# Causal mask of the attention heads: added by VectorE instead of by TensorE products

**Profile.** One profiled execution on the slowest core, in us unless ns is written; L12 is line 12 of the kernel. 1 busy time (PEld: TensorE's weight loads), 2 busy tenths in 40 slices (PEclk: granted clock), 3 DMA queues, 4 the chain that ended last, 5 costly groups with the idle time before them and its releaser, 6 DMA issues.

```text
span 1394.9 us, 23291 instructions
## 1 busy us (share of the span) xinstructions
PE 1347.0 (97%) x9836; PEld 1107.9 (79%) x9836; DVE 907.9 (65%) x995; ACT 454.3 (33%) x623; POOL 499.4 (36%) x310
## 2 busy tenths in 40 slices
PE   7999999998999979997999999999999999999997
PEld 6877888876777679996788878888888888888886
DVE  4547844364466534434668789877876796669877
ACT  2133543132434423323312432222222344333430
POOL 0000221141368300100037587866665364445030
PEclk9999999999999999999999999999999999999999
DMA  5111444578447962222222145443445987565662
GB/s 217 46 59 32 137 151 138 150 190 229 140 121 215 264 180 57 51 83 108 90 76 98 70 153 169 167 139 141 166 158 189 328 287 244 184 205 184 197 201 115
DMA packets 144714, 213.81 MB, mean 153 GB/s; under 512 B 79361, under 2 KB 82049, under 8 KB 143969
## 3 DMA queue, kind: packets, MB, share of 16 engines
q1 hardware_dynamic: 144320, 211.26, 47.6%
q10 hardware_dynamic: 288, 1.05, 0.2%
HBM read 137.75 MB, written 66.39 MB: 146 GB/s over the span
## 4 chain that ended last, share of the span: by engine, by line
PE 49%; DVE 2%; POOL 1%; issue 1%; ACT 0%; DVEq 0%; POOLq 0%; ACTq 0%
PE banks L2452 22%; PE banks L2340 17%; PE banks L2252 6%; PE banks L2328 2%; POOL tile_h L3027 1%; PE banks L2301 1%; POOL tile_s L3027 0%; DVE wout_lo L2683 0%; PE banks L2288 0%; DVE first_relu L2819 0%; PE banks L2279 0%; PE banks L2271 0%; PE banks L2263 0%; DVE y_all L2703 0%; DVE y_all L2699 0%
## 5 line engine op out<-in xcount | busy, mean ns | idle before, releaser
L2452 PE MATMUL banks<-stage_b_hi,stage_a_hi 128*128 128x512 f32 x448 | 174.3, 389 | 0.0
L2452 PE MATMUL banks<-stage_b_lo,stage_a_hi 128*128 128x512 f32 x448 | 174.3, 389 | 0.0
L2452 PE MATMUL banks<-stage_b_hi,stage_a_lo 128*128 128x512 f32 x448 | 174.3, 389 | 0.0
L2847 DVE TENSOR_TENSOR stage_a_lo<-stage_a_raw,stage_a_hi 128x1024 fp32r<-128x1024 f32 x56 | 98.2, 1753 | 35.0 <-ACT stage_a_hi L2613 35.0
L2452 PEld LDWEIGHTS banks<-stage_b_hi,stage_a_lo 128*128 128x128 f32 x448 | 84.1, 188 | 17.6
L2452 PEld LDWEIGHTS banks<-stage_b_hi,stage_a_hi 128*128 128x128 f32 x448 | 84.1, 188 | 17.4
L2452 PEld LDWEIGHTS banks<-stage_b_lo,stage_a_hi 128*128 128x128 f32 x448 | 84.1, 188 | 17.3
L2613 ACT ACTIVATE stage_a_hi<-stage_a_raw 128x1024 fp32r<-128x1024 f32 x56 | 59.4, 1061 | 116.6 <-DMA stage_b_raw<-in_w_ffn 94.0
L399 PE MATMUL banks<-xT_hi,win_hi 128*128 128x512 f32 x304 | 96.4, 398 | 0.0
L399 PE MATMUL banks<-xT_lo,win_hi 128*128 128x512 f32 x304 | 93.8, 389 | 0.0
L399 PE MATMUL banks<-xT_hi,win_lo 128*128 128x512 f32 x304 | 93.6, 389 | 0.0
(11 more groups left out here) (415 smaller groups left out, 3619.4 us busy)
## 6 DMA issues: line engine op xcount, KB each, us to landing
stage_b_raw<-in_w_ffn SPq DMA_DIRECT2D x50, 512.0 KB, 5.0
stage_a_raw<-hid_s SPq DMA_DIRECT2D x32, 512.0 KB, 3.9
w_landed<-in_w_ffn SPq DMA_DIRECT2D x30, 512.0 KB, 4.9
hid_s<-tile_s SPq DMA_DIRECT2D x60, 256.0 KB, 4.3
stage_a_raw<-hid_h SPq DMA_DIRECT2D x24, 512.0 KB, 3.9
hid_h<-tile_h SPq DMA_DIRECT2D x42, 256.0 KB, 2.0
win_raw<-in_w_in SPq DMA_DIRECT2D x20, 512.0 KB, 3.5
x_tok<-in_x SPq DMA_DIRECT2D x8, 512.0 KB, 7.2
```

What stands on the lines that cost most here:

```text
L2452: last = nc.tensor.matmul(ps[:, bank, :], s[a][:, j, tok], s[b][:, j, :], start=p == 0 and j == 0 and n == 0, stop=p == NP - 1 and j == 1 ...
L2847: V.tensor_tensor(s["a_lo"][:], s["a_raw"][:], s["a_hi"][:].bitcast(F32), ALU.subtract).then_inc(lo2, 1)
```

**Timings so far.**

- median time: 1403.91 us
- span of the profiled execution: 1394.9 us
- TensorE (PE) busy over the span: 1347.0 us (97%)
- VectorE (DVE) busy: 907.9 us (65%)
- ScalarE (ACT) busy: 454.3 us (33%)
- attention sweeps, 326 to 496 us: mask products in st (L1190): 64, mean 238 ns
- the same: mask products in s_item (L1157): 56, and 8 more for head 0 ahead of the sweeps
- 325 to 497 us (172 us): PE, DVE, ACT busy: 166.33, 85.28, 66.79 us

**Task.**

```python
def causal_block_attention(q, k, v):          # q, k: 96 wide (64 + 32 rotary), v: 64 wide, 8 heads
    def one_block(args):
        q_blk, i = args                       # 128 queries
        s = jnp.einsum('bqhd,bkhd->bhqk', q_blk, k).astype(jnp.float32) * scale
        qpos = i * ATTN_BLOCK + jnp.arange(ATTN_BLOCK)
        s = jnp.where(kpos[None, :] <= qpos[:, None], s, -jnp.inf)
        p = jax.nn.softmax(s, axis=-1).astype(v.dtype)
        return jnp.einsum('bhqk,bkhd->bqhd', p, v)
```

**Modification.** The mask products are gone from s_item and st. In the row maximum of an s_item's last stretch, one VectorE instruction adds a tile of zeros and -1e30 (made by GpSimd) to the scores in PSUM and takes the maximum. Ahead of each exponential VectorE adds the 128x128 mask to the diagonal block in PSUM (mask), and ScalarE now waits for that. VectorE's queue is laid out anew around the masks: each reciprocal comes ahead of the row maxima of its turn. The two tiles that this needs room for are paid with a smaller merge mask (one level of 12 loaded) and a zeros tile of half the width, read twice by each clearing transfer.

```diff
@@ -841,7 +841,7 @@
     solve = mem.at("solve", 82, [P, NB, SB, SB])
     solved = [mem.at(f"solved{c}", kb, [P, SB, SB]) for c, kb in enumerate((18, 34))]
     outer = mem.at("outer", 30, [P, NB, 256])
-    k.own_merge = mem.at("own_merge", 111, [P, 12, CH], I32)
+    k.own_merge = mem.at("own_merge", 111, [P, 1, CH], I32)
     k.eye = mem.at("eye", 114, [P, CH])
     k.mask = mem.at("mask", 114.25, [P, P])
     k.first_tiles = [mem.at(n, 115 + j, [P, RT, CH]) for j, n in enumerate(("inverse_t_0", "inverse_0", "low_t_0"))]
...
@@ -861,12 +861,12 @@
     k.att_out = mem.at("att_out", 191, [P, HALF])
     k.att_hi, k.att_lo = mem.at("att_hi", 193, [P, HALF], F32R), mem.at("att_lo", 195, [P, HALF], F32R)
     causal = mem.at("causal", 1.5, [P, P])
-    causal_r = mem.at("causal_r", 2, [P, P], F32R)
+    later = mem.at("later_keys", 112, [P, HALF])
     ident_r = mem.at("ident_r", 2.5, [P, P], F32R)
     top = mem.at("row_max", 3, [P, TT])
     tops = mem.at("row_max_parts", 3.25, [P, 2, TT])
     top_r = mem.at("neg_row_max_r", 3.125, [P, TT], F32R)
-    zeros = mem.at("zeros", 112, [P, HALF])
+    zeros = mem.at("zeros", 190, [P, HALF // 2])
     own_hi = mem.at("own_hi", 197, [P, HALF], F32R)
     dram = lambda name, shape: nc.dram_tensor(name, shape, F32, kind="Internal").ap()
     nope_d, rope_d, key_d = ([dram(f"{n}_d{j}", [NH * rows, S]) for j in range(2)]
...
@@ -890,6 +890,8 @@
     LATE_TURNS = {0: ("late", None), 1: (None, 7), 2: (6, 5), 3: (4, 3), 4: (2, 1), 5: (0, None), 6: (None, "m")}
     TAKES = [(qt, (0, 1) if qt >= TT // 2 else ((TT - 1 - qt) % 2,)) for qt in S_ORDER] + [("m", (0, 1))]
     BANKS = dict(TAKES)
+    BESIDE = ((7, 6), (5, 4), (3, 2), (1, 0), (None, None), (None, None), (None, None), (None, None))
+    BESIDE_LATE = ((None, None), (None, 7), (6, 5), (4, 3), (2, 1), (0, None), (None, None), (None, None))
     USES = [sum(b in banks for _, banks in TAKES) for b in range(2)]
     FREES = [n - 1 for n in USES]
...
@@ -1008,7 +1011,9 @@
                 leaves(name)
             sp.wait_ge(zeroed, 1)
             for part in clear_parts:
-                sp.dma_start(part, zeros[0:part.shape[0], :]).then_inc(zeros_out, 16)
+                n = part.shape[0]
+                sp.dma_start(part.rearrange("n (a d) -> n a d", a=2),
+                             zeros[0:n, :].rearrange("n (o d) -> n o d", o=1).to_broadcast([n, 2, HALF // 2])).then_inc(zeros_out, 16)
             sp.wait_ge(values_taken, RT)
             for c in range(NB):
                 sp.dma_start(solve[:, c, :, :], blocks(k.low_d, c)).then_inc(solve_in, 16)
...
@@ -1028,7 +1033,7 @@
                         sp.dma_start(dst, src).then_inc(reloaded, 16)
                     for p in range(2):
                         own = slice(64 * p, 64 * p + 64)
-                        sp.dma_start(k.own_merge[own, :, :], t["merge"][own, :, own]).then_inc(small_in, 16)
+                        sp.dma_start(k.own_merge[own, :, :], t["merge"][own, 11:12, own]).then_inc(small_in, 16)
                         sp.dma_start(k.eye[own, :], t["ident"][own, own]).then_inc(small_in, 16)
                     sp.dma_start(k.mask[:], t["chunk_mask"]).then_inc(small_in, 16)
                 if h == 5:
...
@@ -1150,12 +1155,7 @@
                 for n, b in enumerate(BANKS[qt]):
                     take(h, qt, b)
                     keys = slice(n * HALF, min((n + 1) * HALF, (qt + 1) * P))
-                    diag = keys.stop == (qt + 1) * P
-                    width = keys.stop - keys.start
-                    last = mm(ps[:, b, 0:width], q, k_hi[z][0:96, keys], start=True, stop=not diag)
-                    if diag:
-                        last = mm(ps[:, b, width - P:width], causal_r[:], ident_r[:], start=False, stop=True)
-                    last.then_inc(item[b], 1)
+                    mm(ps[:, b, 0:keys.stop - keys.start], q, k_hi[z][0:96, keys], start=True, stop=True).then_inc(item[b], 1)
 
             def m_item(h):
...
@@ -1183,11 +1183,8 @@
                     out = ps[:, T[g][b], lo - b * HALF:HALF]
                     q = slice(lo, (b + 1) * HALF)
                     keys = slice(kt * P, (kt + 1) * P)
-                    diag = lo == kt * P
                     for n, (kk, qq) in enumerate(((k_hi, q_hi), (k_hi, q_lo), (k_lo, q_hi))):
-                        last = mm(out, kk[z][0:97, keys], qq[z][0:97, q], start=n == 0, stop=n == 2 and not diag)
-                    if diag:
-                        last = mm(out[:, 0:P], ident_r[:], causal_r[:], start=False, stop=True)
+                        last = mm(out, kk[z][0:97, keys], qq[z][0:97, q], start=n == 0, stop=n == 2)
                 last.then_inc(st_ready, 1)
 
             def pv(h, kt):
...
@@ -1228,7 +1225,7 @@
 
             for name in FRONT[EARLY:8]:
                 front(name)
-            pe.wait_ge(causal_rr, 2)
+            pe.wait_ge(ident_rr, 1)
             pe.wait_ge(key_ready, 1)
             pe.wait_ge(consts_set, 1)
             for qts, name in (((7, 6), FRONT[8]), ((5, 4), FRONT[9]), ((3, 2, 1, 0), None)):
...
@@ -1296,7 +1293,7 @@
             def sweep(h, more):
                 late = h + 1 in LATE
                 for kt in range(TT):
-                    act.wait_ge(st_ready, TT * h + kt + 1)
+                    act.wait_ge(masked, TT * h + kt + 1)
                     if TT * h + kt >= 3:
                         act.wait_ge(pv_done, TT * h + kt - 2)
                     A_(probs[kt % 3][:, kt * P:S], flat(T[kt % 2])[:, kt * P:S], ACT.Exp, scale=SCALE)\
...
@@ -1370,7 +1367,18 @@
                     for n, b in enumerate(BANKS[qt]):
                         dve.wait_ge(item[b], USES[b] * h + nth(qt, b) + 1)
                         width = min(HALF, (qt + 1) * P - n * HALF)
-                        V.reduce_max(tops[:, n, qt:qt + 1], ps[:, b, 0:width], AX_X).then_inc(a_free[b], 1)
+                        scores, peak = ps[:, b, 0:width], tops[:, n, qt:qt + 1]
+                        if n * HALF + width == (qt + 1) * P:
+                            V.tensor_tensor_reduce(scores, scores, later[:, HALF - width:HALF], 1.0, NEG, ALU.add, ALU.max, peak)\
+                                .then_inc(a_free[b], 1)
+                        else:
+                            V.reduce_max(peak, scores, AX_X).then_inc(a_free[b], 1)
+
+            def mask(h, kt):
+
+                dve.wait_ge(st_ready, TT * h + kt + 1)
+                own = flat(T[kt % 2])[:, kt * P:(kt + 1) * P]
+                V.tensor_tensor(own, own, causal[:], ALU.add).then_inc(masked, 1)
 
             def max_row(h, between=None):
                 for b in range(2):
...
@@ -1400,47 +1408,60 @@
             rotate(0)
             rest(("nope", 0))
             rest(("rope", 0))
-            dve.wait_ge(causal_in, 16)
-            V.tensor_copy(causal_r[:], causal[:]).then_inc(causal_rr, 1)
-            V.tensor_copy(ident_r[:], ident[:]).then_inc(causal_rr, 1)
+            V.tensor_copy(ident_r[:], ident[:]).then_inc(ident_rr, 1)
             step.mark(V.memset(tops[:], NEG))
             step.wait()
+            dve.wait_ge(later_set, 2)
             maxima(0, (7, 6))
             maxima(0, (5, 4))
             rest(("nope", 1))
             maxima(0, (3, 2))
             maxima(0, (1, 0))
             max_row(0, ("key", 1))
+            dve.wait_ge(causal_in, 16)
             for h in range(NH - 1):
-                if h + 1 in LATE:
-                    rest(LATE[h + 1], A)
-                for qts, n in (((7, 6), 0), ((5,), 1), ((4,), 2), ((3, 2), 3), ((1, 0), None)):
-                    maxima(h + 1, qts)
-                    if h == 1 and n == 1:
+                late = h + 1 in LATE
+                for kt, qts in enumerate(BESIDE_LATE if late else BESIDE):
+                    before, after = qts
+                    mask(h, kt)
+                    if late and kt == 0:
+                        rest(LATE[h + 1], A)
+                    if h == 1 and kt == 3:
                         rest(("rope", 1))
-                    if h and n is not None:
-                        invert(h - 1, n)
-                max_row(h + 1)
-            for n in range(4):
-                invert(NH - 2, n)
-
-            def own_leaves():
+                    if h and kt < 4:
+                        invert(h - 1, kt)
+                    if before is not None:
+                        maxima(h + 1, (before,))
+                    if after is not None:
+                        maxima(h + 1, (after,))
+                    if kt == (6 if late else 4):
+                        max_row(h + 1)
+
+            def own_leaves(n):
 
...
+            for kt in range(TT):
+                mask(NH - 1, kt)
+                if kt < 4:
+                    invert(NH - 2, kt)
+                else:
+                    own_leaves(kt - 4)
             dve.wait_ge(first_exps, 1)
             V.tensor_tensor(k.first_rd[:], hT[:, T_R:T_R + RT, 0:CH], k.first_decay[:], ALU.mult)
```

(41 more changed lines are left out.)

**Outcome.** Change in run time: +0.51%.

The changed kernel takes 1407.81 us, the median of 7 runs (1400.04 to 1413.19), against 1397.99 us for the kernel before in the same comparison. The ratio of the paired runs is 1.0051, with a 95% interval from 1.003 to 1.0072: slower by about 7 us, 4 to 10 us by the interval. Single executions spread over 11.7 us in the kernel before and 13.2 us in the changed one, so the two profiled executions, whose spans lie 14.5 us apart, are used to find places; the size of the whole comes from the ratio.

A forecast was written before the change was run, and what follows sets the result against it. TensorE was taken to bound the attention sweeps, busy for 166.33 of 172 us. A gain of 9.6 us against costs of 3.2, 4.8, 3.6 and 1, with 1.5 back, summed to +1.5 us: 1405.4 us, from 1398.5 to 1410.

The forecast's parts named there:

- Within 0.2%: Whole kernel: time stays within 0.2% of the kernel before; chance 0.37, against 0.30 for faster and 0.33 for slower.
- the early reciprocal: Sweeps 4 to 6: first reciprocal ahead of the next head's row maxima starts them 1.6 us later; 3 x 1.6 = 4.8 us lost.
- The gain: TensorE's queue in attention: 128 removed mask products save 0.075 us each, 9.6 us.
- The wait for the last exponential: End of each head: mask add of about 0.3 us plus hand-over of 0.1 comes in front; 8 x 0.4 = 3.2 us lost.
- The row of maxima: Sweeps 0 to 3: made only after the seventh mask add, its copy delaying the eighth mask; 4 x 0.9 = 3.6 us lost.
- 1.5 us back from smaller loads: Ahead of the stage after attention: smaller loads give back 1.5 us.
- longer maxima: VectorE's row maxima combined with a mask add are somewhat longer; 1 us lost.

**Why the kernel became slower, and what the prediction had right and wrong.**

**The main cause.** The change removed work from TensorE, about 11 us, and gained by it. It lost about 9 us by the order in which VectorE's queue was laid out anew, and other waits and a later start took another 9 us. In sweeps 4 to 6 (the attention heads 4 to 6, which have no late projection beside them) the first reciprocal of the previous head came to stand ahead of the next head's row maxima. It waits for ScalarE's copies and takes 0.94 us, and TensorE, whose next product needs the banks that the maxima free, stood idle for 2.2 us three times instead of 0.5 us. Behind each idle stretch the granted clock fell from 2.4 to 1.2 GHz, for 3.5 to 6.5 us. These three sweeps went from 60.5 to 69.7 us. With only that reciprocal put back behind the maxima they took 58.3 us, the clock stayed at 2.4 GHz, and the kernel was 9 us (5 to 13) faster than the changed one (ratio to the kernel before 0.9987 in place of 1.0051). The kernel before with that reciprocal moved ahead, and nothing else changed, was slower by 0.44% (0.21 to 0.67%), 6 us, close to the measured loss of 7 us.

**The whole.** The prediction was 1405.4 us, in a range from 1398.5 to 1410, with a sum of +1.5 us; the median was 1407.81 us, and the paired difference +7 us (4 to 10). The time lay inside the range, in part by luck: the forecast started from 1403.91 us, and in the comparison the kernel before took 1397.99 us. The measured ratio on 1403.91 us gives 1411 us, just outside. "Within 0.2%" was called the likeliest case, and it was not: the kernel became slower by 0.5%.

**The step that failed** is the price of the early reciprocal. The prediction found it and had its mechanism, a start of the maxima 1.6 us later and a TensorE with nothing else to do, and priced it 3 x 1.6 = 4.8 us. As idle time that is right: in the kernel before with the reciprocal moved alone, the sweep in which the clock held lost 1.5 us. But the sum took TensorE's clock as given. In the two sweeps of that run in which the clock fell the loss was 3.1 us. In the changed kernel the three sweeps lost 11.5 us against the same kernel with the reciprocal put back. TensorE's waits for the maxima there account for 4.6 us of it (6.5 against 1.9 us); the other 6.9 us are put down to the half clock, which lasted about 17 us in all.

Those 6.9 us are of one execution. Every execution has its mean granted clock on record, and the span times the share that was not granted is an estimate of what the clock cost. Its average is 24 us in the changed kernel (7 executions), 20 us with the reciprocal put back (10), 19 us in the kernel before (25) and 23 us in the kernel before with the reciprocal moved (10). (The 7 are of another comparison than the rest.) So the early reciprocal costs about 4 us by the clock in either kernel, give or take 2, about as much as by idle time. Without the clock's part the changed kernel is, by this estimate, 1.3 us slower than the kernel before, close to the forecast of +1.5 us; some luck is in that, since other terms of the sum missed in both directions. The Trainium skill, page "TensorE: Matmul & The Clock Gate", section "What's actually happening", says of this clock: "the default state is throttled, and activity releases the throttle", with 1.2 and 2.4 GHz as its two states. By that rule the trace agrees: the windows show 0.50 right behind the idle stretches, and 1.00 again after 3.5 to 6.5 us of busy matmuls. The fall in the projection stage, told below, came without an idle stretch.

**The gain** was forecast as 128 products of 0.075 us, 9.6 us, from the distance to the next product's start. With the products put back beside the VectorE masks the kernel was 0.79%, 11 us, slower, and six sweeps gave 0.088 us for each, 11.3 us for 128. The step is right and a little low. The record of such a product shows 0.22 us; the distance between starts is what it costs.

**The wait for the last exponential** was priced at 0.4 us in each of 8 sweeps. The mask add takes 0.30 us, as forecast. The 0.29 us of idle time that it read in the kernel before was that of the weight load; TensorE's products had none. In the changed kernel TensorE's idle time before the last value product is 0.47 us in each of sweeps 0 to 3, and its weight load waits 0.87 us. In sweeps 4 to 6 only the weight load waits, 0.53 us, and the products have no idle time. In sweep 7 it is 0.32 us. So the price was right for half of the sweeps.

**The row of maxima** (the eight maxima of the next head, turned into a row by TensorE) **behind the seventh mask add** was priced at 0.9 us in each of four sweeps. With the row put ahead of that add, sweeps 1 to 3 gave 0.72 us each. That is right in place and near in size, but the kernel's time with it could not be told from that without (ratios to the kernel before of 0.9985 and 0.9987).

**1.5 us back from smaller loads** has no support: no row was given for it, and no run shows it. The wait for the load of the next stage's data at the end of attention did vanish in the changed kernel, but because attention ended later. It vanished as well in the kernel before with only the reciprocal moved, whose loads are not smaller. With the reciprocal put back in the changed kernel, TensorE waited 4.2 us there, against 1.9 us in the kernel before, and the work that waits for the load began at 501.6 us in place of 496.8 us.

**Other costs** took what the removed products gave to the repaired kernel, the changed one with the reciprocal put back. In its trace the next stage begins 5.6 us later than in that of the kernel before, though 11 us of products are gone, so about 17 us came in. The longer wait for the load is 2.3 us of it, the row of maxima about 3 us, and attention starts 2.9 us later. The other 9 us were not taken apart by a run, and these are sums of single executions: over all of them the repaired kernel is as fast as the kernel before (ratio 0.9987, 0.9967 to 1.0006). Among them are TensorE's waits for row maxima in sweeps 1 to 3, 2.8 us against 0.5 us before, where every reciprocal still stands ahead of the maxima of its turn, and the waits for the last exponential, 1.9 us. The prediction gave 1 us for longer maxima and nothing for the order of the queue in these sweeps.

**What stays open.** In the trace of the changed kernel TensorE's clock also falls in the projection stage, at 176 to 183 us, and this gives the later start: ScalarE's two copies of the projection around that place start at 164.29 and 182.25 us in the kernel before and at 163.98 and 185.12 us in the changed one, and from there on the distance stays near 2.9 us up to the first score product of the sweeps (325.5 and 328.2 us). The traces of the three kernels made from the changed one show the same fall; in the kernel before and in the one made from it the clock holds, with the same instructions on TensorE. Whether the change brings this, or it is the luck of where the clock falls, isn't known. A single trace can mislead here: the profiled execution of the kernel before had a mean clock of 0.991, and the 25 others of that kernel lay between 0.982 and 0.990.

**What to carry to other kernels.**

When work moves from TensorE to another engine, read that engine's new queue first: an instruction that waits for something late, put ahead of the one that frees TensorE's banks, can cost nearly as much as the moved work was worth, here 9 of 11 us. Price a new idle stretch of TensorE twice, once as idle time and once for the lower clock behind it, which here cost about as much again as the idle time. And look at what the end of the stage waits for: when a load sets it, a faster stage gains less than its sum. Where the clock falls differs from execution to execution, so read its cost from many executions and only its place from a trace.

**What the runs showed of the hardware that was not expected.**

- At the turns from one head to the next into sweeps 4 to 6, idle stretches of 2.0 to 2.2 us, in a TensorE that was busy before and after, were followed by 1.2 GHz in five of six cases of the traces (three in the changed kernel, two in the kernel before with only the reciprocal moved); in the sixth the clock held. In the trace of the kernel before, with 0.49 us idle at the same turns, it held every time.
- The clock also fell where TensorE counts as busy the whole time. In the projection stage of the changed kernel TensorE works from 174.03 us for 4.5 us on 32 products of two columns each. The windows of 2 us show (window; its length, busy time of TensorE, its weight loads, VectorE, ScalarE and GpSimd; then the granted clock, the DMA share and GB/s):

```profile
174.00:176.00 2.00, 2.00 (x20) 1.97 (x18) 1.60 (x1) 1.62 (x2) 0.27 (x1) 1.00 0.00 0
176.00:178.00 2.00, 2.00 (x13) 2.00 (x14) 0.00 (x0) 1.97 (x2) 0.77 (x1) 0.63 0.65 262
178.00:180.00 2.00, 2.00 (x7) 1.71 (x8) 0.00 (x0) 0.26 (x2) 0.00 (x0) 0.50 0.00 0
```

A busy share of 2.00 of 2.00 is thus no sign that the clock is granted; the column of the clock has to be read as well.
